# Gathering and scattering by groups of four experts inside the expert loop, one or two more places in the weight ring of block 1, transposes for the FFN rows, and another order in the attention

**Trace summary.** The page is one execution under the profiler, slowest core; times in us unless marked ns, Lnnn a source line. Parts: engine busy times, 40 slices in busy tenths (PEclk is TensorE's granted clock), DMA queues, the critical chain, the costliest instruction groups (busy, mean ns, idle before and its releaser), DMA issues. The chain is left out here.

```text
span 3178.0 us, 37164 instructions
## 1 busy us (share of the span) xinstructions
PE 2889.0 (91%) x16078; PEld 2004.6 (63%) x16078; DVE 729.8 (23%) x1446; ACT 410.3 (13%) x799; POOL 16.4 (1%) x36
## 2 busy tenths in 40 slices
PE   7989988888898888888899998999999999989998
PEld 3654333233576322222688887888888888788887
DVE  2231100001322100000211336431121133644112
ACT  1032201001102200000100221110010022120000
POOL 0000000000000000000000000000000000000000
PEclk9999999999999999999999999999999999999999
DMA  8312499999752699999544523034334353303340
GB/s 354 159 54 105 197 427 428 429 429 428 310 207 80 255 427 429 428 428 428 223 155 158 193 108 132 6 117 147 144 145 159 142 190 127 124 12 106 133 158 28
DMA packets 58936, 691.68 MB, mean 218 GB/s; under 512 B 10336, under 2 KB 12896, under 8 KB 14272
## 3 DMA queue, kind: packets, MB, share of 16 engines
q1 hardware_dynamic: 54544, 684.97, 53.6%
q10 hardware_dynamic: 4272, 4.95, 0.4%
HBM read 688.84 MB, written 1.05 MB: 217 GB/s over the span
## 5 line engine op out<-in xcount | busy, mean ns | idle before, releaser
L1306 PE MATMUL banks<-main,weight_ring 128*128 128x256 f32 x2560 | 559.4, 379 | 6.6 <-DVE main L1398 6.6
L953 PE MATMUL banks<-weight_ring,main 128*64 128x512 f32 (+1 forms) x1024 | 476.8, 622 | 78.9 <-DMA weight_ring<-in_up 75.6
L1306 PEld LDWEIGHTS banks<-main,weight_ring 128*128 128x128 f32 x2560 | 486.1, 190 | 74.0 <-issue 8.1
L954 PE MATMUL banks<-weight_ring,main 128*64 128x512 f32 (+1 forms) x1024 | 477.9, 623 | 0.0
L953 PEld LDWEIGHTS banks<-weight_ring,main 128*64 128x64 f32 (+1 forms) x1024 | 126.4, 128 | 382.0 <-issue 370.3
L1317 PE MATMUL banks<-main,weight_ring 128*128 128x256 f32 x1408 | 310.4, 379 | 0.0
L981 PE MATMUL banks<-weight_ring,main 128*64 128x512 f32 (+1 forms) x1024 | 241.7, 627 | 64.2 <-DMA weight_ring<-in_down 51.9
L1317 PEld LDWEIGHTS banks<-main,weight_ring 128*128 128x128 f32 x1408 | 267.5, 190 | 36.4
L1507 PE MATMUL banks<-main,weight_ring 128*128 128x256 f32 x1248 | 276.0, 381 | 0.0
L1507 PEld LDWEIGHTS banks<-main,weight_ring 128*128 128x128 f32 x1248 | 237.0, 191 | 36.2 <-issue 4.5
L981 PEld LDWEIGHTS banks<-weight_ring,main 128*64 128x64 f32 (+1 forms) x1024 | 72.1, 130 | 232.3 <-issue 232.3
(11 more groups left out here) (375 smaller groups left out, 2516.8 us busy)
## 6 DMA issues: line engine op xcount, KB each, us to landing
weight_ring<-in_gate SPq DMA_DIRECT2D x64, 2048.0 KB, 16.6
weight_ring<-in_up SPq DMA_DIRECT2D x64, 2048.0 KB, 21.1
weight_ring<-in_down SPq DMA_DIRECT2D x64, 2048.0 KB, 17.5
weight_ring<-in_f_in SPq DMA_DIRECT2D x44, 2048.0 KB, 8.2
weight_ring<-in_ada_w SPq DMA_DIRECT2D x24, 2048.0 KB, 12.9
weight_ring<-in_mix_in SPq DMA_DIRECT2D x24, 2048.0 KB, 8.1
weight_ring<-in_f_out SPq DMA_DIRECT2D x44, 1024.0 KB, 4.8
weight_ring<-in_w_in SPq DMA_DIRECT2D x6, 2048.0 KB, 24.3
```

The lines of the kernel that those rows point to most:

```text
L953: pe.matmul(K.PS[0:S, hf, :], xe[:, q, k, 0:S], g[:, k, :], start=k == 0, stop=k == KC - 1, tile_position=(0, 0))
L954: m = pe.matmul(K.PS[64:64 + S, hf, :], xe[:, q, k, 0:S], u[:, k, :], start=k == 0, stop=k == KC - 1, tile_position=(0, 64))
L1306: m = pe.matmul(K.PS[:, 4 + c, g * SEQ:(g + 1) * SEQ], w[:, k, g, c * P:(c + 1) * P], H[:, k, :], start=g + k == 0, stop=g == 1 and k == K ...
```

**Starting point.**

- median of 3 runs: 3179.84 us (3179.83 to 3180.16)
- the profiled execution: time, span: 3179.81 us, 3178.0 us
- PE busy: 2889.0 us, 91% of the span
- DVE, ACT busy: 729.8 us (23%), 410.3 us (13%)
- DMA: bytes, mean rate: 691.68 MB, 218 GB/s
- mean granted TensorE clock: 0.964

**Task.**

```python
hx, hc = modulate(x, norm1_g[i], sh1, sc1), modulate(ctx, norm1_g[i], csh1, csc1)   # adaLN, six vectors from c @ ada_w
px = hx @ w_in[i]                                       # fourier, pool, q, k, v
ax = attention(q: 4 heads of 128, k and v: x and ctx)   # softmax over 512 keys; over 256 for ctx
x = x + g1 * (concat[fourier_mix, pool_mix, ax] @ w_out[i])
x = x + g2 * expert_choice_ffn(modulate(x, norm2_g[i], sh2, sc2), ...)
# and the same for ctx in layer 0

def expert_choice_ffn(h, w_router, w_gate, w_up, w_down):   # 16 experts, each takes its 32 best tokens
    aff = softmax(h @ w_router)
    g, idx = top_k(aff.T, 32)
    xs = h[idx]                                             # 16 x 32 rows
    y = (silu(xs @ w_gate) * (xs @ w_up)) @ w_down          # per expert, 1024 -> 1024 -> 1024
    return zeros.at[idx].add(y * g)
```

**Patch.**

**Ring.** The ring has a place of its own list (`place_tiles`): six as before for the whole program, a seventh (`SPARE`, in memory that holds block 2's constants and low-rank weights later) for the tiles of block 1, and an eighth (`MIXED`, on the attention's and mixers' output, from the last output projection on) for the experts' tiles. A table of constant waits replaces the modulo rule. The constant `before` (512 columns), which nothing used, is gone.

**Gather.** The selection is made for four experts at a time (`choose`), 128 columns for each token tile; `gather` makes half the features of one stream, and `expert_columns` names what is read out. Group 0 is gathered at the end of `mix_route_stage`, groups 1 to 3 one piece per expert inside the loop. The scaling by the inverse norm moves from ACT to DVE. Evictions of group 0 go to ACT and DVE in turn, those in the loop to ACT. POOL's copy is gone.

**Experts and scatter.** The loop is written out. The hidden rows are turned by transposes instead of products with the identity. The transposes of the shares and the scatter are done for each group inside the loop; what is left behind the last expert is group 3's scatter. Each group's scatter is added to the residual by DVE on its own.

**Attention.** The scores run two jobs ahead and stand behind the transposes; the maximum of the next job stands ahead of the reciprocal; the next job's exponents stand ahead of the read-out of the transposes.

The diff, cut to its core:

```diff
-    def slot(self, n):
-        return self.ring[:, n % SLOTS, :]
+    def slot(self, n):
+        return self.places[self.home[n]]
...
     def refill(self, sp, n0, count):
         for n in range(n0, n0 + count):
-            if n + SLOTS < len(self.tiles):
+            if n + 1 in self.due:
                 sp.wait_ge(self.used.h, n + 1)
-                self.issue(sp, n + SLOTS)
+                self.follow(sp, n)
...
+        K.place_tiles(allowed, {0: [SPARE], **{TILES1 * layer + ROUTED - 2: [MIXED] for layer in range(layers1)}},
+                      {TILES1 * (layer + 1): [MIXED] for layer in range(layers1)})
...
             scores(0)
+            scores(1)
             for i in range(n):
-                if i + 1 < n:
-                    scores(i + 1)
...
                     m = pe.transpose(K.PS[:, 2 + i % 2, j * P:(j + 1) * P], prob[:, i % 2, j * P:(j + 1) * P], K.ident)
                 K.mark(m, K.pe2)
+                if i + 2 < n:
+                    scores(i + 2)
                 pe.wait_ge(K.act2.h, K.act2.at(2 * i + 2))
...
+            largest(0)
+            for i in range(n):
+                if i + 1 < n:
+                    largest(i + 1)
                 v.wait_ge(K.act.h, K.act.at(i + 1))
                 K.mark(v.reciprocal(stat[:, i, 3:4], stat[:, i, 2:3]), K.dve)
...
+            exponents(0)
+            normalized(0)
+            for i in range(n):
+                if i + 1 < n:
+                    exponents(i + 1)
                 a_.wait_ge(K.pe2.h, K.pe2.at(2 * i + 1))
                 K.mark(a_.activation(probT[:, i % 2, 0:kt * P], K.PS[:, 2 + i % 2, 0:kt * P], ACT.Copy), K.act2)
+                if i + 1 < n:
+                    normalized(i + 1)
...
+def gather(pe, M, S, g, piece, bank):
+    s, half = piece // 2, piece % 2
+    for c in range(4):
+        for t in range(TT):
+            m = pe.matmul(bank[:, c * P:(c + 1) * P], M.Htm[:, s * TT + t, (4 * half + c) * P:(4 * half + c + 1) * P],
+                          M.selr[g % 2][:, (t * S + s) * P:(t * S + s + 1) * P], start=c + t == 0, stop=c == 3 and t == TT - 1,
...
+            pe.wait_ge(K.chosen.h, K.chosen.at(1))
+            for piece in range(2 * S):
+                K.mark(gather(pe, M, S, 0, piece, K.PS[:, piece, :]), K.pe2)
...
+            for e in range(NE + 1):
+                if e < NE:
+                    if e % 4 == 0 and e > 0:
+                        pe.wait_ge(K.staged.h, K.staged.at(8 * S * (e // 4)))
+                    if e > 0:
+                        pe.wait_ge(K.dve.h, K.dve.at(2 * e - 1))
+                    gate_up(e, 0)
+                if e > 0:
+                    turn_hidden(e - 1)
+                if e < NE:
+                    gate_up(e, 1)
+                if e > 0:
+                    down_up(e - 1)
+                for g, piece, i in gathers(e):
...
+                    K.mark(gather(pe, M, S, g, piece, K.PS[:, 5, :]), K.gathered)
+                for g, bank in turns(e):
...
+                for g, p, bank in scatters(e):
...
```

More of the change, by code:

```diff
@@ L655, in _, with exponents @@
         def _(a_):
-            for i in range(n):
-                h, qt, k0, kt = jobs[i]
-                a_.wait_ge(K.dve.h, K.dve.at(3 * i + 2))
+            def exponents(i):
+                kt = jobs[i][3]
+                a_.wait_ge(K.dve.h, shifted(i))
                 if i >= 2:
@@ new lines, in moe_stage, with first, down, gathers @@
+def moe_stage(K, M, R, ga, shift, gate, streams):
+    n0, S = K.eaten, streams
+    hs, hT = M.hs, M.hT
+    TURNED, GIVEN = 2, 6
+    def first(e):
+        return n0 + (4 + 6 * (e - 1) if e else 0)
+    def down(e):
+        return n0 + 6 * NE - 2 if e == NE - 1 else first(e + 1) + 4
+    def gathers(e):
+        g, piece = e // 4 + 1, e % 4
+        return [(g, piece, 2 * S * (g - 1) + piece)] if g < 4 and piece < 2 * S else []
+    def turns(e):
+        return {0: [(0, GIVEN)], 4: [(1, GIVEN)], 8: [(2, GIVEN)], 12: [(3, 5)]}.get(e, [])
+    def scatters(e):
+        if e == NE:
+            return [(3, p, (5, 6, 7, 0, 1, 2, 3, 4)[p]) for p in range(4 * S)]
+        g, part = (e - 5) // 4, (e - 5) % 4
+        if e < 5 or part == 3:
+            return []
+        a, b = ((0, 3), (3, 6), (6, 8))[part] if S == 2 else ((0, 2), (2, 3), (3, 4))[part]
+        return [(g, p, 6 + p % 2) for p in range(a, b)]
+    with K.nc.Block() as block:
@@ L1025, in _ @@
[L1025 to L1039 removed]
+            K.refill(sp, n0, 6 * NE)
@@ L2478, in _ @@
                 K.load(sp, [(R[:, :, 0:SEQ], T["xT"]), (R[:, :, SEQ:], T["ctxT"])], K.tokens)
-                for n in range(min(SLOTS, len(K.tiles))):
-                    K.issue(sp, n)
+                K.follow(sp, -1)
         K.end()
```

503 lines of the change are left out of this document (240 added, 263 removed).

**Effect.** New time over old: 0.9761, so faster.

The changed kernel took 3106.12 us (median of 4 runs, 3099.45 to 3108.16) beside 3180.0 us for the kernel before on the same chip: a ratio of 0.9761 (95% interval 0.9744 to 0.9778). Run again later, it took 3099.39 us (5 runs, 3095.05 to 3106.55), ratio 0.9753 (0.9738 to 0.9768). Forecast were 3101.5 us, 78.3 us less.

What follows compares the result with a forecast made beforehand. DMA was taken to bound the expert loops, and PE, DVE and ACT the stages ahead of them. Layer 0's -53.2 and layer 1's -25.1 sum to -78.3: 3179.8 becomes 3101.5 us, 8-in-10 range 3085 to 3128.

Steps and rivals of the forecast that it cites:

- Gather: Between the code's transpose and the first expert product: -22.5 us in layer 0, -12.1 in layer 1.
- half speed for 5.6 of 10.3 us: Layer 0's gather: 24 passes at half speed in the first 5.6 us, then 40 passes in 4.7, together 10.3.
- Places: Two ring places filled before the expert loop leave 88 instead of 90 tiles to fetch: -9.8 us in each layer.
- Scatter and the end of layer 0: Last read-out to next opening, 30.85 us, becomes 10.5; two scatter pieces delay the last down product by 0.6: net -19.8.
- Attention: Scores two jobs ahead: wide jobs 0.2 us longer, first and last jobs gain; -0.5 us layer 0, -0.7 layer 1.
- The ring: Attention's wide jobs: normalization, transposes, scores, maximum, reciprocal, next normalization; 3.34 us a job against 3.14 before.
- End of layer 1: Last down tile's landing to block 2: constants' load issued at X + 13.0, block 2 at X + 25.75, -2.5 us.
- I let the load land when the ring is done: Layer 1's end: the constants' load lands at X + 25.2, when the ring's fetch of block 2's first tiles is over.
- Work in the loop at no price: Gather and scatter moved into the expert loops are covered by PE's waits for DMA: price 0.
- 33 us of net work and 27 us of cover: Layer 0's loop: moved work adds net 33, so PE has 417 us to do in 444; 27 us cover left.
- PE takes the loop: Rival: PE limits layer 0's loop below clock 0.89; at 0.85 22 us more, about 3123 us; chance 0.16.
- The constants' -0.6: Opening: 512 constant columns (0.26 MB) no longer loaded ahead of the first weights, 0.6 us less.

Runs made afterwards that it cites:

- Six and seven places: The changed kernel with the six ring places of before, or with seven, the eighth gone: 3122.02 us, ratio 0.981, and 3112.88 us, ratio 0.9783.
- the kernel with five pieces: The changed kernel with each gather piece inside the loop done five times, same result each time: 3143.94 us, ratio 0.9892.

**Why the prediction was right.**

**Gather** (-22.5 and -12.1; -23.6 and -13.0 came). The mechanism is the forecast's; the passes took 8.94 and 5.45 us instead of 10.3 and 6.5, since the clock came back sooner: 0.82 on average over layer 0's, where half speed for 5.6 of 10.3 us would have been 0.73. It differs from trace to trace: over all kernels with this gather the passes took 8.94 to 10.31 us in layer 0, with granted clocks from 0.82 to 0.70, and 5.34 to 6.78 in layer 1, so the forecast's figures lie in the range. No run undoes the gather alone. That the gain is its own is read from the stretch, where 64 narrow passes stand in the place of 64 wide ones and the share's transposes.

**Places** (-9.8 a layer). Six and seven places show them one by one: 10.0 and 9.7 us for two. Layer 1's loop in the table gave 8.2, since the rest of the change takes 1.5 us back there, as the kernel with six places shows. The forecast had put that at nothing in layer 1.

**Scatter and the end of layer 0** (-19.8, less 0.6 ahead of the last product). The end is 10.27 us (forecast 10.5), and a group moved back behind the loop cost 8.0 us.

**Attention** (-0.5 and -0.7; -1.0 and -0.7 came). The ring was named rightly and is 3.31 us long; taking the maximum out of it gave 14.1 us. What the forecast lacked lies behind the attention: with the new order the clock stays at 1.00 into the next stage, worth 2.9 and 1.5 us, more than the stretch itself. The order as changed gave some 6 us in all and left 14.1 on the table.

**End of layer 1** (-2.5; -0.9 came). The load was held, as forecast, but the step "I let the load land when the ring is done" was short by 1.6 us. The load's issue took 0.35 us and was not held as the one of the earlier trace rows; the constants had landed 9.9 us after it, at X + 23.1, with the ring still moving, and the vectors behind them only at X + 27. The Trainium skill ("DMA: Bandwidth & Descriptors", Queues, rings and completion order) has each DMA engine go round the queues by packets; the trace agrees that the load was not shut out, and shows that its share was small, 0.88 MB in 9.9 us from issue to landing, 89 of some 427 GB/s.

**Work in the loop at no price.** Nearly right (0.8 and 1.5 us with six places), but its cover was mis-sized. 33 us of net work and 27 us of cover stood in the sum; the windows show 399.57 busy us at clock 0.98 beside 383.96 at 0.95, 27 us more at full clock, and the kernel with five pieces found room for 54 more. The cover was counted in busy time at before's granted clock of 0.95, and that clock rose to 0.98 when the work filled the waits: at full clock the loop's 399.57 us are 392 of 444.9, which leaves 53. So the rival "PE takes the loop" was further off than its chance of 0.16. Products in place of transposes left the clock at 0.98 and 0.96, so what the Trainium skill ("TensorE: Matmul & The Clock Gate", Part 4: PE-mode transpose) says of transposes had no effect that shows here, where they stand among products.

**What the sum had not.** The constants' -0.6 didn't show: PE's first product, which waits for DMA, began at 18.06 us, where before had 17.93, and the first scores came 1.45 us later, with a granted clock of 0.90 over the first 40 us where before had 0.97 (`ada_w` products of 2.88 and 3.26 us that took 1.92). Over all runs the first scores lie between 160.9 and 164.2 us. On the other side stand 2.9 and 1.5 us between attention and code, of which the first Fourier product alone is 1.7 and 1.5 (1.97 us where before had 3.69, and 1.96 for 3.50). They weren't foreseen, and the kernel with the attention of before ties them to the attention's order. Layer 1's opening (-1.5) and block 2 (+1.2) lie within what the same code varies by (110.8 to 113.3 us and 1622.8 to 1628.9 over the runs after the change). The table's differences miss the forecast by 6.5 us on one side and 8.6 on the other. That their sum came within 2.1 us of it is luck in part.

**What to carry to other kernels.**

Where one stage is bound by transfers and the stages ahead of it can't fetch, move work into the transfer-bound stage and count the memory that becomes free as places in the ring: a place was worth 4.8 to 4.9 us, one tile's time. When two jobs are interleaved, follow the new order round as a ring on every engine before calling a wait removed: here one operation in front of another cost 14 us. Look at the granted clock at the start of the next stage too: the order of the last jobs was worth 4.4 us there. When you count cover, take PE's work at full clock and mark the experts by an instruction of their own; busy time over a stretch counted too much. A small load that everything waits for can go early, ahead of the bulk in its queue, as soon as its memory is free: here that gave 14.2 us.

**What was not expected of the hardware.**

More work for PE between its waits raised its granted clock from 0.94 to 1.00 in the same window, and 384 passes added in layer 0's loop, 44 us of work, cost 3.4 us at most. The order of operations in the attention decided the granted clock of the stage behind it: its first product took 1.97 us at 1.00 or 3.65 at 0.51. A load of 62 KB took 13.4 us from issue to landing behind 864 KB on its own queue, while DMA as a whole moved 408 to 434 GB/s over the first 8 us; before, when the ring's queue had run empty, it was 4.0 us. And one program's executions differed by up to 13 us (3095.05 to 3108.16, in two series), more than the smaller of these effects.
